# Two layers in alternating slots, and the squared decay computed by ScalarE

## The diff under test

Layer 0's first ten pairs keep slots 0 to 9. Slots 10 to 21 take layer 1's pairs 0 to 5 and layer 0's pairs 10 to 15 in turn, and slots 22 to 31 layer 1's last ten. Tables computed from this order say in which slot each output block, norm and transpose goes. Pairs 10 to 15 of layer 0 all use buffer set 0; the other set's memory becomes a third `UT`. `HG` has three buffers, `XR` three instead of four. Squares of the norms write their unused output into the `SG` buffers. The input weights come in eight pieces per layer instead of four, with a semaphore each, and row block 4's load no longer waits for one of them. The sample steps sit in slots 1, 2, 23 to 31 and behind the loop. The squared decay moves from GpSimd's `tensor_tensor` to a ScalarE `Square`. The core of the diff:

```diff
+def slot_tables():
+    pair_at = [(0, q) for q in range(10)]
+    for i in range(6):
+        pair_at += [(1, i), (0, 10 + i)]
+    pair_at += [(1, q) for q in range(6, 16)]
...
+OUT_TILES = ((0, 0), (0, 1), (0, 2), (1, 0), (0, 3), (1, 1), (1, 2), (1, 3))
+OUT_SLOT = [5, 5, 6, 7, 9, 11, 13, 14, 15, 16, 17, 18, 19, 20, 21, 22, 23, 23, 24, 25, 26, 27, 28, 28, 29, 30, 31, 32, 32, 32, 32, 32]
...
+def pair_set(q):
+    return q % 2 if q < 10 else 0
...
+def a2_on_act(q):
+    return q >= 0
...
-        XR = [sb("XR%d" % i, [128, D], F32) for i in range(4)]
+        HGA = [sb("HG%d" % i, [128, NCH, T], BF16) for i in range(3)]
+        XR = [sb("XR%d" % i, [128, D], F32) for i in range(3)]
...
         def act(e):
...
+            def a_squared(q):
+                e.wait_ge(act_ea, 2 * q + 2)
+                if q:
+                    e.wait_ge(dve_bt, q)
+                else:
+                    e.wait_ge(pe_tr, 4)
+                e.activation(out=A2M, in_=TR[pair_set(q)], func=AF.Square).then_inc(act_a2, 1)
...
         def pool(e):
-                c0 = half * D + j * 512
-                e.dma_start(out=W_in[l][:, :, c0:c0 + 512],
+                c0 = half * D + p * 256
+                e.dma_start(out=W_in[l][:, :, c0:c0 + 256],
...
-                if 0 < t <= NP:
-                    a_squared(t - 1)
+                if pl == 0 and not a2_on_act(pq):
+                    a_squared(pq)
...
         def sp(e):
             def load_xn(n):
-                if b == 4:
-                    e.wait_ge(ld_win[0][1], 16)
...
         def pe(e):       # behind the loop
-            for o in range(2 * NP - LAG, NB - 1):
-                out(o)
-            sample(2 * NP)
-            out(NB - 1)
+            out(27)
+            out(28)
...
+            samp_out(1)
+            out(29)
...
+            samp_leave(lambda c: E0[:, c, 64:128], TS, PG)
+            out(30)
...
+            samp_leave(lambda c: ST[:, c, :], 19, PA)
+            out(31)
```

More of the change, by code:

```diff
@@ L32 @@
 NB = 32
-LAG = 5
+S32 = 32
+def slot_tables():
[3 more added lines that the diff above has]
+    pair_at += [(1, q) for q in range(6, 16)]
+    at = [[0] * NP, [0] * NP]
+    for s, (l, q) in enumerate(pair_at):
+        at[l][q] = s
+    return pair_at, at
+PAIR_AT, AT = slot_tables()
+OUT_TILES = ((0, 0), (0, 1), (0, 2), (1, 0), (0, 3), (1, 1), (1, 2), (1, 3))
+OUT_OF = [(l, 4 * t + r) for l, t in OUT_TILES for r in range(4)]
+OUT_IX = {x: o for o, x in enumerate(OUT_OF)}
@@ new lines @@
+NORM_SLOT = {n: T_AT[n][0] for n in T_AT}
+NORM_SLOT[16] = 10
+NORMS = [[n for n in range(4, NB) if NORM_SLOT[n] == s] for s in range(S32 + 1)]
+TMID = [[n for n in range(4, NB) if T_AT[n] == (s, 0)] for s in range(S32 + 1)]
+TEND = [[n for n in range(4, NB) if T_AT[n] == (s, 1)] for s in range(S32 + 1)]
+UT_OF = {(0, 0): 0, (0, 1): 1, (0, 2): 0, (1, 0): 1, (0, 3): 2, (1, 1): 0, (1, 2): 1, (1, 3): 2}
+HG_OF = {(0, 0): 0, (0, 1): 1, (0, 2): 0, (1, 0): 2, (0, 3): 1, (1, 1): 0, (1, 2): 1, (1, 3): 0}
@@ new lines, with before_in, prev_pair, rstd_on_act @@
+UT_ORDER = ((0, 0), (0, 1), (0, 2), (1, 0), (0, 3), (1, 1), (1, 2), (1, 3))
+HG_ORDER = OUT_TILES
+def before_in(order, homes, tile):
+    same = [x for x in order[:order.index(tile)] if homes[x] == homes[tile]]
+    return same[-1] if same else None
+def prev_pair(s):
+    return PAIR_AT[s - 1] if s else (None, None)
+def rstd_on_act(n):
+    s = NORM_SLOT.get(n, 0)
+    return s == 0 or PAIR_AT[s - 1][0] == 0
+ACT_RS = {}
+POOL_RS = {}
+for _n in range(NB):
+    if rstd_on_act(_n) and (_n < 4 or NORM_SLOT[_n] < S32):
+        ACT_RS[_n] = 2 * len(ACT_RS) + 2
+    else:
+        POOL_RS[_n] = 2 * len(POOL_RS) + 2
@@ new lines, in xn_of, with set_prev @@
+def xn_of(n):
+    return n % 2 if n < 16 else 0
+XN_USE = {n: sum(1 for m in range(4, n + 1) if xn_of(m) == xn_of(n)) for n in range(4, NB)}
+XN_PREV = {n: max([m for m in range(4, n) if xn_of(m) == xn_of(n)], default=None) for n in range(4, NB)}
+def pair_set(q):
+    return q % 2 if q < 10 else 0
+def set_prev(q):
+    same = [p for p in range(q) if pair_set(p) == pair_set(q)]
+    return same[-1] if same else None
+def a2_on_act(q):
+    return q >= 0
+A2_POOL = [sum(1 for p in range(q + 1) if not a2_on_act(p)) for q in range(NP)]
@@ new lines, with po_users @@
+A2_ACT = [sum(1 for p in range(q + 1) if a2_on_act(p)) for q in range(NP)]
+def po_users():
+    seq = []
+    for s in range(S32 + 1):
+        outs = OUTS[s]
+        seq += [("out", o) for o in outs[:1]] + [("tr", n) for n in TMID[s]] + [("out", o) for o in outs[1:]] + [("tr", n) for n in TEND[s]]
+    trs_at, outs_at, t, o = {}, {}, 4, 0
+    for kind, i in seq:
+        if kind == "out":
+            trs_at[i] = t
+            o += 1
+        else:
+            outs_at[i] = o
+            t += 1
+    return trs_at, outs_at
@@ new lines, with ends @@
+TRS_AHEAD, OUTS_AHEAD = po_users()
+def ends(*steps):
+    at, total = {}, 0
+    for name, n in steps:
+        total += n
+        at[name] = total
+    return at
+PS = ends(("rows0", 1), ("inproj0", 1), ("state0", 1), ("gates", 1), ("state1a", 1), ("state1b", 1), ("out0", 1), ("rows1", 1),
+          ("inproj1", 1), ("leave1", 1), ("grouped", 1), ("out1", 1), ("leave0", 1), ("leave2", 1))
+VS = ends(("ut0", 1), ("xb0", 1), ("state0", 2), ("conv0", 1), ("conv", 6), ("convb", 1), ("conv16", 1), ("gates", 2), ("gates2", 2),
+          ("state1a", 1), ("state1b", 1), ("bt", 1), ("steps", 8), ("hg0", 1), ("hkeep", 1), ("res0", 1), ("ut1", 1), ("xb1", 1),
+          ("win01", 5), ("win2", 4), ("leave1", 1), ("win3", 5), ("z", 1), ("zb", 1), ("hg1", 1), ("res1", 1), ("fin", 1),
+          ("leave0", 1), ("leave2", 1))
@@ new lines @@
+AS = ends(("sq0", 1), ("silu0", 1), ("tanh", 2), ("exp", 2), ("ln", 1), ("em", 1), ("sq1", 1), ("silu1", 1), ("leave1", 1), ("sq2", 1),
+          ("leave0", 1), ("leave2", 1))
+GS = ends(("rs0", 2), ("xs0", 1), ("rs1", 2), ("xs1", 1), ("rs2", 2))
+FIN_AHEAD = [sum(1 for o in FIN_IX if OUT_SLOT[o] < s) for s in range(S32 + 1)]
+SETS_AHEAD = [sum(1 for r in range(1, s) if PAIR_AT[r - 1][0] == 0) for s in range(S32 + 1)]
+XN_AT = {5: 0, 6: 1, 7: 2, 8: 2, 9: 3, 10: 4, 11: 5, 12: 6, 13: 7, 14: 7, 15: 8, 16: 9}
@@ new lines, with xr_slot @@
+XN_LOADS = [[n for n in range(5, NB) if XN_AT.get(n) == s] for s in range(S32)]
+XN_LATE = [[n for n in range(5, NB) if n not in XN_AT and NORM_SLOT[n] - 1 == s] for s in range(S32)]
+def xr_slot(o):
+    free = -1 if o < 3 else OUT_SLOT[o - 3] + OUT_OF[o - 3][0]
+    want = max(OUT_SLOT[o] - 2, 0)
+    return (want, 0) if want > free else (free, 1)
+XR_EARLY = [[o for o in range(29) if xr_slot(o) == (s, 0)] for s in range(S32)]
+XR_LATE = [[o for o in range(29) if xr_slot(o) == (s, 1)] for s in range(S32)]
@@ L175, in build_program @@
         ld_st1 = sem("ld_st1")
-        ld_win = [[sem("ld_win%d_%d" % (l, j)) for j in range(4)] for l in range(2)]
+        ld_win = [[sem("ld_win%d_%d" % (l, j)) for j in range(8)] for l in range(2)]
         ld_wout = [sem("ld_wout%d" % l) for l in range(2)]
@@ L305, in lru_gates @@
                 e.wait_ge(pool_cast, n + 1)
-                if n:
+                if ci == 0 and pl == 1:
+                    e.wait_ge(act_zs, 2 * pq + 2)
+                elif n:
                     e.wait_ge(act_th, 2 * n)
@@ L323, in grouped, with samp_clear @@
                     last.then_inc(pe_z, 1)
[L325 to L354, removed]
+            def samp_clear(s):
+                if s == 2:
+                    e.wait_ge(dve_s, VS["ut0"])
+                elif s == 23:
+                    e.wait_ge(dve_s, VS["xb0"])
+                    e.wait_ge(act_s, AS["silu0"])
+                elif s == 24:
+                    e.wait_ge(dve_s, VS["state0"])
+                elif s == 25:
+                    e.wait_ge(dve_s, VS["gates"])
+                elif s == 26:
+                    e.wait_ge(dve_s, VS["state1b"])
+                elif s == 27:
+                    e.wait_ge(dve_s, VS["res0"])
+                elif s == 28:
+                    e.wait_ge(dve_s, VS["ut1"])
+                elif s == 29:
+                    e.wait_ge(dve_s, VS["xb1"])
+                    e.wait_ge(act_s, AS["silu1"])
+                elif s == 30:
+                    e.wait_ge(dve_s, VS["leave1"])
+                    e.wait_ge(act_s, AS["leave1"])
+                elif s == 31:
+                    e.wait_ge(dve_s, VS["z"])
             def samp_rows(xs):
@@ L474, in pe @@
             last.then_inc(pe_vec, 1)
[L475 to L483, removed]
-                    out(t - LAG)
-                inproj(t, 0, 1)
-                if t < NP:
-                    lru_gates(t, 0)
-                    inproj(t, 1, 1)
-                    lru_gates(t, 1)
-                else:
-                    inproj(t, 1, 1)
-                    grouped(t)
-                for b in blocks(t)[-1:]:
-                    transposes(b)
@@ new lines, in pe @@
+            for s in range(S32):
```

(288 more changed lines are left out.)

986 lines of the change are left out of this document (456 added, 530 removed).

## What the kernel has to compute

```python
def recurrent_layer(x, ...):                       # layer 0
    u = rmsnorm(x, g)
    xb, gate = split(u @ w_in, 2)                  # 1024 -> 2 * 1024
    xc = conv(xb, width 4) + b
    r, ig = sigmoid(xc @ w_r + b_r), sigmoid(xc @ w_i + b_i)   # 8 blocks of 128
    log_a = -8 * r * softplus(-lam)
    a, mult = exp(log_a), sqrt(1 - exp(2 * log_a))  # the second exp is a squared
    h[t] = a[t] * h[t-1] + mult * ig * xc
    return x + (h * silu(gate)) @ w_out

def pool_layer(x, ...):                            # layer 1, on layer 0's output
    u = rmsnorm(x, g)
    xb, gate = split(u @ w_in, 2)
    z = (window_mean(xb, w) - xb) @ w_grp + b_grp   # 4 groups, w = 2, 4, 8, 16
    return x + (z * scale * silu(gate)) @ w_out
```

## The kernel as it stood

| | |
|---|---|
| time, median of 3 | 529.75 us (529.46 to 532.94) |
| profiled execution: its span, slowest core | 530.8 us |
| spans of the 8 cores | 522.1 to 530.8 us |
| TensorE matmul busy | 423.5 us (80%) |
| VectorE busy | 392.1 us (74%) |
| ScalarE busy | 307.3 us (58%) |
| GpSimd busy | 256.4 us (48%) |
| mean granted TensorE clock | 0.948 |
| squared decay on GpSimd (line 1039), 16 times | 40.1 us, 2509 ns each |
| gating product on GpSimd (line 1074), 16 times | 38.7 us, 2420 ns each |

### One profiled run, no edit

How to read it: one execution, slowest core, us unless ns; L and a number is a source line. 1 busy time by engine, 2 the same in 40 slices (tenths; PEclk the granted TensorE clock), 3 DMA queues, 4 the chain that set the end, 5 groups by cost and what they waited for, 6 DMA issues and landing times.

```text
span 530.8 us, 8350 instructions; the slowest of 8 cores (522.1 to 530.8 us)
## 1 busy us (share of the span) xinstructions
PE 423.5 (80%) x2312; PEld 198.0 (37%) x2312; DVE 392.1 (74%) x485; ACT 307.3 (58%) x471; POOL 256.4 (48%) x313
## 2 busy tenths in 40 slices
PE   1242868679888888778879889999979999999991
PEld 1111323233333333333334436444434446444440
DVE  1711498999999999789997875686775777677575
ACT  5002798989998888678984523335471542443332
POOL 4001388886877776775567732142332642223131
PEclk9995897979999999979998989999998999999997
DMA  7999723997956232333313442542233222322075
GB/s 219 170 150 203 206 87 80 197 173 146 148 187 192 87 114 85 119 119 114 107 59 113 134 140 92 152 160 81 79 121 118 69 95 91 90 96 81 40 244 217
DMA packets 28787, 68.71 MB, mean 129 GB/s; under 512 B 2403, under 2 KB 13667, under 8 KB 28726
## 3 DMA queue, kind: packets, MB, share of 16 engines
q1 hardware_dynamic: 17270, 55.07, 31.2%
q0 software_dynamic: 11472, 13.11, 17.0%
HBM read 63.64 MB, written 18.36 MB: 154 GB/s over the span
## 4 chain that ended last, share of the span: by engine, by line
PE 39%; DVE 18%; issue 15%; ACT 11%; DMA 9%; POOL 6%; DVEq 1%; ACTq 0%; POOLq 0%; SPq 0%
PE PG L296 13%; PE PA L296 8%; PE PO L463 7%; DMA W_in<-a_w_in 6%; DVE WK L738 4%; POOL HG L1074 3%; DVE WK L796 3%; DVE WK L728 3%; DMA XN<-x_p 3%; PE PR L321 3%; DVE WK L764 2%; PE PO L274 2%; ACT XS L510 2%; ACT WK L547 2%; PE PG L373 2%
## 5 line engine op out<-in xcount | busy, mean ns | idle before, releaser
L296 PE MATMUL PA<-UT,W_in 128*128 128x512 bf16 x512 | 121.4, 392 | 12.1 <-DMA W_in<-a_w_in 12.1
L296 PE MATMUL PG<-UT,W_in 128*128 128x512 bf16 x512 | 125.6, 396 | 6.3 <-DVE WK L892 2.3
L463 PE MATMUL PO<-W_out,HG 128*128 128x512 bf16 x464 | 104.9, 379 | 4.1 <-POOL HG L1074 3.3
L738 DVE SCALAR_TENSOR_TENSOR WK<-PA,VT,WK 128x511 f32<-128x511 f32 (+2 forms) x96 | 71.8, 748 | 25.9 <-ACT WK L528 18.9
L537 ACT ACTIVATE WK<-PG 128x1024 f32<-128x1024 f32 x32 | 32.7, 1023 | 97.8 <-PE PG L296 92.4
L296 PEld LDWEIGHTS PG<-UT,W_in 128*128 128x128 bf16 x512 | 51.3, 101 | 73.6 <-issue 19.1
L296 PEld LDWEIGHTS PA<-UT,W_in 128*128 128x128 bf16 x512 | 50.4, 101 | 70.5 <-issue 20.0
L722 DVE TENSOR_TENSOR UT<-PO,VT 128x1024 bf16<-128x1024 bf16 x30 | 36.4, 1215 | 41.4 <-PE PO L274 41.0
L463 PEld LDWEIGHTS PO<-W_out,HG 128*128 128x128 bf16 x464 | 44.2, 98 | 58.4 <-issue 8.3
L1106 POOL COPY ST<-EXT 128x15 f32<-128x15 f32 x32 | 11.8, 372 | 110.2 <-ACT EXT L579 110.2
L274 PE MATMUL PO<-IDENTB,XS 128*128 128x128 bf16 x232 | 19.6, 233 | 37.1 <-POOL XS L1090 26.9
(11 more groups left out here) (172 smaller groups left out, 630.9 us busy)
## 6 DMA issues: line engine op xcount, KB each, us to landing
XR<-x_p SPq DMA_DIRECT2D x34, 512.0 KB, 4.7
XN<-x_p SPq DMA_DIRECT2D x30, 512.0 KB, 4.4
x_p<-XR SPq DMA_DIRECT2D x16, 512.0 KB, 3.0
y_p<-XR SPq DMA_DIRECT2D x16, 512.0 KB, 2.9
W_in<-a_w_in POOLq DMA_DIRECT2D x4, 1024.0 KB, 33.5
W_in<-b_w_in POOLq DMA_DIRECT2D x4, 1024.0 KB, 14.3
W_out<-a_w_out POOLq DMA_DIRECT2D x2, 1024.0 KB, 51.5
W_out<-b_w_out POOLq DMA_DIRECT2D x2, 1024.0 KB, 13.5
```

The source lines that it names most:

```text
L296: last = e.matmul((PG if half else PA)[:, ci, :], lhsT=W_in[l][:, k, m * 128:(m + 1) * 128], rhs=ut[:, k, :], start=(k == 0), stop=(k == N ...
L463: last = e.matmul(bank[:, half, :], lhsT=hg[:, k, s * 128:(s + 1) * 128], rhs=W_out[l][:, k, half * 512:(half + 1) * 512], start=(k == 0), ...
L738: e.scalar_tensor_tensor(out=xc, in0=PA[:, ci, 0:T - d], scalar=vcol(c, V_CW0 + k), in1=xc, op0=ALU.mult, op1=ALU.add).then_inc(dve_conv, 1)
```

## A guess before measuring

With layer 0 alone neither TensorE nor VectorE is full and the loop through taps, gates, scan and gating product bounds; layer 1 alone is near TensorE's limit. 529.75 - 11 - 9 + 1 + 3 = 514 us, range 503 to 528.

## On the chip

Run time went up by 6.4%.

The kernel after took 564.32 us (median of four runs, 563.59 to 565.16) where the one before took 529.75: a ratio of 1.064, 95% interval 1.0606 to 1.0674. The prediction was 514 us. From the page of the kernel after: its span, the busy time of each engine, and the granted clock in 40 slices.

The account below looks back on a forecast made before the run.

Parts of the forecast that it names:

- The packed sample steps: Sample stream packed into ten slots: said to move work that TensorE does anyway, with no term in the sum.
- The alternation: Six alternating slots: a layer 1 slot fills TensorE's 2.4 us idle, at most 14 us; 9 us off for the single buffer set.
- The ten layer 0 slots: The ten slots ahead of the alternating ones: said to keep their pace, no change.
- The square on ScalarE: Layer 0 pairs: costs 1.05 us each, nearly all taken by ScalarE's 1.3 us wait for the gating product; 1 us added.
- The start: First slot: quarter weight pieces and no wait for row block 4; 11 us off, of 39 us.
- The tail: Last block's load waits for a later store, output projection and transposes move behind the last slot: 3 us more.
- The rival: Square lengthens ten layer 0 slots, couples take twice 14.1 us, sample chain stalls TensorE: 546 us; chance of slower 0.07.

## Looking back

### Why the prediction was wrong

The kernel became slower, 564.32 us against 529.75 (ratio 1.064), where 514 had been forecast. Main cause: the new order of the slots made in-order engines wait in two places, which together cost 30 us; what else the new order cost outweighed the gain of the earlier start. With both waits taken away the kernel took 533.4 to 534.3 us; with the early start alone and the old order, 516.84. So from before to after: about -13 us for the start, +17 us for the rest of the change without the two waits, +30 us for the waits.

**The packed sample steps: the step that failed worst.** The prediction put them at nothing, because they move work which TensorE does anyway. In the last ten slots TensorE was busy for 11.9 us more (144.8 against 132.9), but the stretch grew by 29.7. The sample rows are a chain: TensorE, VectorE, ScalarE, TensorE again. Before, it was spread over slots 18 to 31, and no step of it held TensorE for more than 2.7 us. Packed into slots 23 to 31, TensorE reached a link too early and stood for 6.3, 5.0 and 2.8 us. At the waits of 5.0 and 2.8 us the output block that it could have done stood behind the sample step. At the wait of 6.3 us the output block was done, and the copy that TensorE needed was held up in VectorE's queue, behind pooling windows whose input was not there yet. Reordering steps in three slots alone, on both engines, took the kernel from 564.32 to 549.76 us. With both waits taken away the last ten slots still took 153.8 us against 138.4, so the waits are not the whole cost of the packing. The Trainium skill's page "PSUM — Partial Sum Buffer" (Engine vs sequencer instructions) says that the queues of the elementwise engines are strict FIFO and that matmuls start in program order. The traces agree: the output block behind the 5.0 us wait needs nothing from the sample step, and ran only behind it.

**The alternation: -9 us was forecast, +2.8 measured, for less work.** The prediction took TensorE's idle time in a layer 0 slot, 2.4 us, as what a layer 1 slot could fill, and gave a third of it up for the single buffer set. It did not look at which tiles the two layers share. Layer 1's scaled product and layer 0's decay used one buffer; with all layer 1 slots behind all of layer 0's no tanh had to wait for the product. Side by side, the first tanh of a layer 0 pair waited in five of six couples until VectorE had finished two convolutions, a residual and the product. With the product in another buffer the twelve slots took 165.5 us instead of 182.5.

Even so the interleaving filled next to nothing. With both waits gone TensorE was idle for 23.6 us of these twelve slots, against 24.1 with the old order and the same early start. Slots 9 to 31 as a whole took 322.6 us against 317.2, with 40 matmuls fewer. No run interleaves the pairs without packing the sample steps, so which of the two costs the 5 us between them stays open. The Trainium skill's page "Perfetto Trace Analysis" (Optimization Strategy) says that interleaving stretches with different busiest engines may help. Here no gain showed, with the sharing or without.

**The ten layer 0 slots: +13.8 us where no change was forecast.** Not the square (below). The early start alone made the stretch 2.9 us longer. By the SiLU starts of the kernel after, four slots stand out from the usual 14.1 us: 19.1 in slot 2, where a sample step now sits and TensorE waited 5.5 us for it; 15.9 and 16.5 in the two slots that have two norms instead of one; 16.1 behind the slot with two output blocks. Together these are 11.2 us more, in which part of the 2.9 may be counted again. TensorE's waits for the transposes of the added norms add up to 10.0 us, but their two slots are only 4.2 us longer. No run undid these placements, so this share is read from traces alone.

**The square on ScalarE: right.** Forecast: 1.05 us a pair, taken up by ScalarE's wait for the gating product, 1 us in all. Alone in the kernel before it gave a ratio of 1.0005 (0.9978 to 1.0033), and the wait shrank from 11.1 to 4.1 us between 120 and 240 us. Taken back out of the kernel after, it won nothing (568.50 us). A first theory on the result, that ScalarE was full, fell by these two runs.

**The start: right in kind, too small.** Forecast -11, measured -20.3 us in the kernel after; alone in the kernel before, the first slot came 19.1 us earlier and the total fell by 12.9. The prediction held back 28 of 39 us for the gate weights and the later pieces. The gate weights did not hold the start: in the kernel after they were ready at 22.1 us, ahead of the first gates. Some of the gain was lost in the slots behind, and which load did that stays open. That the total of 12.9 comes near the forecast of 11 is luck: the first slot gained more and the later ones lost some.

**The tail:** forecast +3, measured +5.4. Kernels with the old tail gave 29.6 to 32.1 us and those with the new one 33.0 to 35.0, so 3 is about what the change itself costs.

The rival that the prediction named as its way to slower, 546 us, was given a chance of 0.07 and had its parts half right. The packed sample chain did stall TensorE. The couples ran at 30.4 us, above its twice 14.1, for a reason that it did not name. The layer 0 slots did become longer, but not by the square. What it lacked was the check that decides: for every pair of steps that become neighbours, which buffer they share, and which instruction stands ahead of which in each queue.

### What to carry to other kernels

Idle time of the busiest engine is only an upper bound for what interleaving can fill: before counting it, list the buffers that the interleaved parts share, and what each newly adjacent instruction waits for. When a dependent chain of small steps is packed closer, put independent work ahead of each step in the queue of every engine that the chain passes through. Split a change that has several parts: here the one that paid, the earlier start (ratio 0.9772 alone), was hidden under the new order, which did not.

### What the runs showed of the hardware

A wait row books the whole idle time to the releaser that came last. In five waits ScalarE stood 32.5 us before a tanh for VectorE's product. When the shared buffer went, 23.5 us for the gate matmuls stood in that place, and the gain was 17 us: the time between the second-to-last releaser and the last, 2.7 to 3.8 us in each of the five.

TensorE's clock was lower after long waits in the last ten slots. From 403 to 451 us, with waits of 5.0 and 6.3 us in it, it was 0.86 on average in the kernel after, that is, partly at 1.2 instead of 2.4 GHz. After the wait of 6.3 us, 16 matmuls took 6.03 us where 16 alike had taken 3.62:

```profile
426.04 3.62 PE L432 MATMUL PA<-UT,W_in 128*128 128x512 bf16 x16
...
443.68 6.03 PE L432 MATMUL PG<-UT,W_in 128*128 128x512 bf16 x16 [1.70 <-DVE W_in L1091]
```

VectorE's product of two SBUF operands (the gates' product of 128x1024 in f32) took twice as long when GpSimd's gating product ran beside it. The kernel after, alone and then beside it:

```profile
74.03 1.23 DVE L905 SCALAR_TENSOR_TENSOR WK<-WK 128x1024 f32<-128x1024 f32 x1 [0.27 <-ACT WK L712]
...
90.74 2.60 DVE L905 SCALAR_TENSOR_TENSOR WK<-WK 128x1024 f32<-128x1024 f32 x1
```

```profile
89.91 2.35 POOL L1264 TENSOR_TENSOR HG<-WK 128x1024 bf16<-128x1024 f32 x1 [2.45 <-DVE WK L941]
```

The Trainium skill's page "GPSIMD Engine Reference" (Key points) says that the two engines share SBUF interfaces, with contention for VectorE instructions that have two SBUF inputs; these rows agree. The two ran side by side for only 1.5 us. In the six of 16 slots where they overlapped by that much, VectorE's product took 2.60 to 2.69 us and ended 1.08 us after GpSimd's; in the ten others it took 1.22 to 1.24. An estimate from these numbers: in 1.5 us side by side VectorE got done what takes it 0.15 us alone, so it nearly stood still.
